# A decoder block on one core: the order of TensorE's work around h's last transposes, head 0's scores and the last output parts

**Profile.** How to read it: one execution, slowest core, us unless ns; L and a number is a source line. 1 busy time by engine, 2 the same in 40 slices (tenths; PEclk the granted TensorE clock), 3 DMA queues, 4 the chain that set the end, 5 groups by cost and what they waited for, 6 DMA issues and landing times.

```text
span 456.9 us, 6405 instructions
## 1 busy us (share of the span) xinstructions
PE 452.3 (99%) x2306; PEld 385.3 (84%) x2306; DVE 345.9 (76%) x470; ACT 255.5 (56%) x313; POOL 11.6 (3%) x19
## 2 busy tenths in 40 slices
PE   8999999999999999999999999999999999999997
PEld 7888888888888888888888888888888888888885
DVE  4789674686764689868567569989988988988874
ACT  6887654746555554355334537667655656655631
POOL 1000130000000000000000030000000000000000
PEclk9999999999999999999999999999999999999999
DMA  8997755425255434456685245246555555556002
GB/s 260 336 333 255 300 184 184 179 98 184 93 184 185 181 134 160 170 185 230 235 323 184 88 184 212 76 185 220 229 184 186 181 189 197 178 194 216 37 1 92
DMA packets 14993, 84.76 MB, mean 186 GB/s; under 512 B 1664, under 2 KB 2048, under 8 KB 5632
## 3 DMA queue, kind: packets, MB, share of 16 engines
q1 hardware_dynamic: 14832, 84.39, 51.3%
q10 hardware_dynamic: 144, 0.14, 0.1%
HBM read 83.47 MB, written 1.05 MB: 185 GB/s over the span
## 4 chain that ended last, share of the span: by engine, by line
PE 93%; DVE 2%; DMA 2%; SPq 1%; ACT 1%; issue 0%
PE bank L908 27%; PE bank L889 15%; PE bank L890 15%; PE bank L891 15%; PE bank L910 14%; DMA raw<-stream 2%; PE bank L958 1%; PE bank L1067 1%; PE bank L999 1%; PE bank L990 1%; PE bank L1015 1%; SPq L230 1%; DVE qkv L882 1%; PE bank L1007 1%; DVE gates L588 0%; SPq L234 0%
## 5 line engine op out<-in xcount | busy, mean ns | idle before, releaser
L552 DVE TENSOR_TENSOR w_lo<-raw,w_hi 128x2048 fp32r<-128x2048 f32 x73 | 166.7, 2289 | 41.0 <-ACT w_hi L310 40.7
L310 ACT ACTIVATE w_hi<-raw 128x2048 fp32r<-128x2048 f32 x73 | 139.1, 1914 | 36.2 <-PE bank L891 32.4
L908 PE MATMUL bank<-acts,w_hi 128*128 128x512 f32 x544 | 136.8, 393 | 0.0
L889 PE MATMUL bank<-w_hi,acts 128*128 128x512 f32 x312 | 123.7, 397 | 0.0
L890 PE MATMUL bank<-w_lo,acts 128*128 128x512 f32 x312 | 121.7, 390 | 0.0
L891 PE MATMUL bank<-w_hi,acts 128*128 128x512 f32 x312 | 121.7, 390 | 0.0
L908 PEld LDWEIGHTS bank<-acts,w_hi 128*128 128x128 f32 x544 | 98.3, 189 | 18.1 <-DVE acts L791 0.2
L910 PEld LDWEIGHTS bank<-acts,w_lo 128*128 128x128 f32 x544 | 74.5, 190 | 5.5
L910 PE MATMUL bank<-acts,w_lo 128*128 128x256 f32 x544 | 76.1, 282 | 0.0
L891 PEld LDWEIGHTS bank<-w_hi,acts 128*128 128x128 f32 x312 | 58.6, 188 | 12.5
L889 PEld LDWEIGHTS bank<-w_hi,acts 128*128 128x128 f32 x312 | 58.7, 188 | 11.2
(11 more groups left out here) (101 smaller groups left out, 295.0 us busy)
## 6 DMA issues: line engine op xcount, KB each, us to landing
raw<-stream SPq DMA_DIRECT2D x73, 1024.0 KB, 4.8
raw<-stream SPq DMA_DIRECT2D x16, 256.0 KB, 7.4
x_tok<-x SPq DMA_DIRECT2D x4, 256.0 KB, 5.8
out<-qkv SPq DMA_DIRECT2D x4, 256.0 KB, 2.1
qkv<-xT SPq DMA_DIRECT2D x3, 256.0 KB, 6.8
qkv<-norm_ffn SPq DMA_DIRECT2D x1, 512.0 KB, 8.2
qkv<-xT ACTq DMA_DIRECT2D x1, 132.0 KB, 3.6
qkv<-xT SPq DMA_DIRECT2D x1, 128.0 KB, 5.6
```

Of the source, the lines that this page charges most:

```text
L310: act.activation(w_hi[:, slot, :], raw[:, slot, :], ACT.Copy).then_inc(hi_ready, 1)
L552: dve.tensor_tensor(w_lo[:, slot, :], raw[:, slot, :], w_hi[:, slot, :].bitcast(F32), ALU.subtract).then_inc(lo_ready, 1)
L889: pe.matmul(out_, st(0), mv(0), start=start, stop=False)
L908: pe.matmul(pair[:, a, :], weight_tile(0, k), operand(k, slice(0, 2 * SEQ)), start=k == 0, stop=False)
```

**Starting point.**

- time, median of 3: 459.22 us (458.67 to 460.29)
- the profiled execution: 458.81 us, span 456.9 us
- TensorE (PE) busy: 452.3 us (99%)
- VectorE (DVE) busy: 345.9 us (76%)
- ScalarE (ACT) busy: 255.5 us (56%)
- TensorE's granted clock: 1.0
- TensorE's waits from 60 us to the end: before L999 (head 1) 0.4 us, before L1067 (h's last quarter) 0.3 us, before L908 0.2 us
- slices 24 to 38 of 40, VectorE busy: 80 to 90% and more
- output stores: 4 of 256 KB, 2.1 us each from issue to landing

**Reference program.**

```python
xn  = rmsnorm(x, norm_mix)                 # x: 256 tokens x 1024
z   = xn @ w_in                            # [B_A | C_A | X_A | Q | K | V | G_A | G_B], 8 x 1024 columns
a   = (B_A * causal_dwconv3(C_A * X_A)) @ w_out_a
b   = attention(qknorm(Q), qknorm(K), V) @ w_out_b      # 8 heads of 128, causal, 256 tokens in one block
h   = x + (sigmoid(G_A) * a + sigmoid(G_B) * b) @ w_o
hn  = rmsnorm(h, norm_ffn)
g, u = causal_dwconv3(hn @ w_up) + bias    # 2 x 2816 columns
out = h + (silu(g) * u) @ w_down
```

**Modification.** Three places. (1) The last section of the down products: the four output parts were closed together, all with the second half of the hidden pair last. Now the first two parts are closed, then the third by itself, then the fourth in two pieces of 256 columns that have banks of their own; what the fourth part's bank held is added to x_tok by VectorE ahead of that. The last store is issued from ScalarE's queue. The loop over pairs runs one time less, with its last turn written out. (2) Around h's last transposes: the first halves of both tiles of the first up unit stand ahead of `turn_h(3)`, and the first halves of the second up unit's tiles follow it, ahead of the first unit's second halves; three of the banks are others. (3) Head 0's scores stand after three of the unit's four k tiles, not after two.

```diff
-        r_ps = {"x": banks[5], "h": banks[0]}
+        r_ps = {"x": banks[5], "h": banks[2]}
+        h_banks = [banks[4], banks[5], banks[0], banks[1]]
+        piece_banks = banks[0:3] + banks[4:6]
...
+OUT_PIECES = [(t, c * HALF, (c + 1) * HALF) for t, c in OUT_PARTS[:3]] + [(1, HALF, HALF + HALF // 2), (1, HALF + HALF // 2, D)]
...
@@ ScalarE, at its end
+            t, a, b = OUT_PIECES[-1]
+            act.wait_ge(out_ready, len(OUT_PIECES))
+            act.dma_start(out[t * P:(t + 1) * P, a:b], out_tok[:, t, a:b]).then_inc(out_stored, 16)
...
@@ VectorE, at its end
-            for n, (t, c) in enumerate(OUT_PARTS):
-                part = slice(c * HALF, (c + 1) * HALF)
+            dve.wait_ge(weights_used, U_FFN + 3 * PAIRS - 1)
+            dve.tensor_tensor(x_tok[:, 1, HALF:], zb[3][:], x_tok[:, 1, HALF:], ALU.add).then_inc(part_added, 1)
+            for n, (t, a, b) in enumerate(OUT_PIECES):
                 dve.wait_ge(down_ready, n + 1)
-                dve.tensor_tensor(out_tok[:, t, part], zb[2 * t + c][:], x_tok[:, t, part], ALU.add).then_inc(out_ready, 1)
+                if n == 3:
+                    dve.wait_ge(part_added, 1)
+                dve.tensor_tensor(out_tok[:, t, a:b], piece_banks[n][:, 0:b - a], x_tok[:, t, a:b], ALU.add).then_inc(out_ready, 1)
...
@@ TensorE
                 if u < HEADS:
-                    gate_half(u, 0)
+                    gate_tiles(u, 0, 2 if u else 3)
                     scores(u)
...
             feature_tile(0, 0, up_pairs[0], 1, half=0)
+            feature_tile(0, 1, up_pairs[0], 1, half=0)
             turn_h(3)
-            feature_tile(0, 1, up_pairs[0], 1, half=0)
+            pe.wait_ge(lo_ready, U_FFN + 2)
+            feature_tile(1, 0, up_pairs[1], 1, half=0)
+            feature_tile(1, 1, up_pairs[1], 1, half=0)
             pe.wait_ge(hT_ready, 4)
             feature_tile(0, 0, up_pairs[0], 1, half=1)
             feature_tile(0, 1, up_pairs[0], 1, half=1).then_inc(weights_used, 1)
             pe.wait_ge(h_added, 1)
             broadcast("h", 2)
-            pe.wait_ge(lo_ready, U_FFN + 2)
-            feature_tile(1, 0, up_pairs[1], 1)
-            feature_tile(1, 1, up_pairs[1], 1).then_inc(weights_used, 1)
+            feature_tile(1, 0, up_pairs[1], 1, half=1)
+            feature_tile(1, 1, up_pairs[1], 1, half=1).then_inc(weights_used, 1)
...
-            for kk in range(2):
-                pe.wait_ge(s_ready, PAIRS + kk)
-                for t, c in OUT_PARTS:
-                    last = down_part(3, kk, t, c, 2, False, kk == 1)
-                    if kk:
-                        last.then_inc(down_ready, 1)
+            j = PAIRS - 1
+            up(0, 1, j * 3 + (U_FFN + 1), j * 2 - 1)
+            up(1, 2, j * 3 + (U_FFN + 2), j * 2)
+            down(j * 3 + (U_FFN + 3), j, close=OUT_PARTS[-1])
+            def down_piece(kk, n):
+                t, a, b = OUT_PIECES[n]
+                last = three_pass(piece_banks[n][:, 0:b - a], lambda h: acts[:, 0, 2 + kk, h, t * P:(t + 1) * P],
+                                  lambda h: weights(h, 3)[:, kk * D + a:kk * D + b], n >= 3 and kk == 0, kk == 1)
+                if kk:
+                    last.then_inc(down_ready, 1)
+            pe.wait_ge(s_ready, PAIRS)
+            down_piece(0, 0)
+            down_piece(0, 1)
+            pe.wait_ge(s_ready, PAIRS + 1)
+            down_piece(1, 0)
+            down_piece(1, 1)
+            pe.wait_ge(up_taken, 2 * PAIRS - 1)
+            for n in range(2, len(OUT_PIECES)):
+                down_piece(0, n)
+                down_piece(1, n)
```

More of the change, by code:

```diff
@@ L195, in build @@
         silu_ready, s_product, s_hi, s_ready = sem("silu_ready"), sem("s_product"), sem("s_hi"), sem("s_ready")
-        down_ready, out_ready = sem("down_ready"), sem("out_ready")
+        down_ready, part_added, out_ready = sem("down_ready"), sem("part_added"), sem("out_ready")
         def quarter(part, k, c):
@@ L266, in _ @@
                     load_ffn(slot, unit_at(j * 3 + (U_FFN - 1 + n)), j * 3 + (U_FFN - 2 + n))
-            for n, (t, c) in enumerate(OUT_PARTS):
-                part = slice(c * HALF, (c + 1) * HALF)
+            for n, (t, a, b) in enumerate(OUT_PIECES[:-1]):
                 sp.wait_ge(out_ready, n + 1)
-                sp.dma_start(out[t * P:(t + 1) * P, part], out_tok[:, t, part]).then_inc(out_stored, 16)
-            sp.wait_ge(out_stored, 16 * len(OUT_PARTS))
+                sp.dma_start(out[t * P:(t + 1) * P, a:b], out_tok[:, t, a:b]).then_inc(out_stored, 16)
+            sp.wait_ge(out_stored, 16 * len(OUT_PIECES))
         @block.gpsimd
@@ L457, in hT_hi_part @@
                 act.wait_ge(h_turned, b + 1)
-                act.activation(acts[:, 1, 4 * c:4 * c + 4, 0, t * P:(t + 1) * P], tb[b][:].rearrange("p (k t) -> p k t", k=4),
+                act.activation(acts[:, 1, 4 * c:4 * c + 4, 0, t * P:(t + 1) * P], h_banks[b][:].rearrange("p (k t) -> p k t", k=4),
                                ACT.Copy).then_inc(hT_hi, 1)
@@ L790, in hT_lo_part @@
                 dve.wait_ge(hT_hi, b + 1)
-                dve.tensor_tensor(acts[:, 1, 4 * c:4 * c + 4, 1, t * P:(t + 1) * P], tb[b][:].rearrange("p (k t) -> p k t", k=4),
+                dve.tensor_tensor(acts[:, 1, 4 * c:4 * c + 4, 1, t * P:(t + 1) * P], h_banks[b][:].rearrange("p (k t) -> p k t", k=4),
                                   acts[:, 1, 4 * c:4 * c + 4, 0, t * P:(t + 1) * P].bitcast(F32), ALU.subtract).then_inc(hT_ready, 1)
@@ L1017, in weigh_values, with gate_tiles @@
                           stop=True).then_inc(o_ready, 1)
-            def gate_half(u, half):
+            def gate_tiles(u, first, last_tile):
                 c, kh = u % 4 // 2, u % 2
-                for k in range(4 * kh + 2 * half, 4 * kh + 2 * half + 2):
+                for k in range(4 * kh + first, 4 * kh + last_tile):
                     for t in range(TT):
@@ L1046, in _ @@
                     turn_probs(u - 1)
-                last = gate_half(u, 1) if u < HEADS else feature_tile(slot, 1, feature_banks(n), 2)
+                last = gate_tiles(u, 2 if u else 3, 4) if u < HEADS else feature_tile(slot, 1, feature_banks(n), 2)
                 last.then_inc(weights_used, 1)
@@ L1061, in _, with turn_tokens @@
                 feature_section(i, U_X, 2)
-            def turn_tokens(b, tokens, added, turned):
+            def turn_tokens(b, bank, tokens, added, turned):
                 c, t = divmod(b, 2)
@@ L1066, in turn_tokens @@
                 for k in range(4):
-                    ins = pe.transpose(tb[b][:, k * P:(k + 1) * P], tokens[:, t, (4 * c + k) * P:(4 * c + k + 1) * P], ident[:])
+                    ins = pe.transpose(bank[:, k * P:(k + 1) * P], tokens[:, t, (4 * c + k) * P:(4 * c + k + 1) * P], ident[:])
                 ins.then_inc(turned, 1)
@@ L1079, in branch_half @@
                     if region == 1 and c and kh == 0:
-                        turn_tokens(0, m_tok, m_sum, m_turned)
-                        turn_tokens(1, m_tok, m_sum, m_turned)
+                        turn_tokens(0, tb[0], m_tok, m_sum, m_turned)
+                        turn_tokens(1, tb[1], m_tok, m_sum, m_turned)
             pe.wait_ge(branch_split, HEADS)
@@ L1091, in turn_h @@
             def turn_h(b):
-                turn_tokens(b, hg_tok, hg_ready, h_turned)
+                turn_tokens(b, h_banks[b], hg_tok, hg_ready, h_turned)
             def wo_half(b, kh):
@@ L1108, in _ @@
                 wo_half(b, 0)
-                turn_tokens(2 + b, m_tok, m_sum, m_turned)
+                turn_tokens(2 + b, tb[2 + b], m_tok, m_sum, m_turned)
             wo_half(0, 1)
@@ L1143, in down_part, with down @@
                                   lambda h: weights(h, slot)[:, kk * D + c * HALF:kk * D + (c + 1) * HALF], start, stop)
-            def down(split, pairs, start=False):
+            def down(split, pairs, start=False, close=None):
                 pe.wait_ge(lo_ready, split)
@@ L1149, in down @@
                     for kk in range(2):
-                        last = down_part(0, kk, t, c, 0, start and kk == 0, False)
+                        last = down_part(0, kk, t, c, 0, start and kk == 0, kk == 1 and (t, c) == close)
                 last.then_inc(weights_used, 1)
@@ L1157, in _ @@
             down(U_FFN + 5, 1, start=True)
-            with pe.Fori(2, PAIRS) as j:
+            with pe.Fori(2, PAIRS - 1) as j:
                 up(0, 1, j * 3 + (U_FFN + 1), j * 2 - 1)
```

**Forecast.** The prediction took TensorE, with work on 99% of the span, to bound the kernel. Its terms, +1.5 + 0 - 0.45 = about +1.0 us, gave 460.2 us, range 459.2 to 461.0.

**After the run.** New time over old: 1.0024, so close to no change.

| | before | after |
|---|---|---|
| time, median of 22 | 458.62 us (457.93 to 460.29) | 459.71 us (459.14 to 460.43) |
| ratio | 1 | 1.0024, 95% interval 1.0017 to 1.0030 |
| the profiled execution | 458.81 us, span 456.9 us | 459.33 us, span 457.4 us |
| TensorE's weight loads waited, at h's last quarter | 0.34 + 0.22 us | 0 |
| ... for the up result's bank, and for the first down unit | 0 | 0.94 + 1.16 us |

The change made the kernel slower by 1.1 us. The two profiled spans are only 0.5 us apart, because the profiled execution of the kernel after was already 0.68 us ahead when h's last quarter was added (268.76 against 269.44), a lead that it had before head 0's scores.

What follows compares the result with a forecast made beforehand.

Steps and rivals of the forecast that it cites:

- VectorE's chain, and not TensorE's idle time, sets what this reordering is worth: Around h's last transposes: VectorE's work behind the row copy delays the first down unit, 1.5 us later despite TensorE's removed wait.
- the row's copy comes 1.8 us later: At h's broadcast: one more half unit, some 2.8 us of matmuls, ahead of it delays VectorE's copy by about 1.8 us.
- nothing on VectorE absorbs the delay: From the row copy to the first pair's last product: VectorE works in order and dense, with 0.30 us idle.
- the first down unit had 0.3 us of slack: At the first down unit: its product ended at 292.81, it started at 293.11, so 1.8 - 0.3 = 1.5 us later.
- one new wait: At the first down unit: TensorE starts it 1.5 us later, the removed wait being lost in the new one.
- moving head 0's scores gives nothing: At head 0's scores: the wait on qkT is before head 1's scores, for ScalarE, so the move was expected to give 0.
- the end gives 0.45 us: At the tail: shorter last add and smaller last store, less the cost of more matmuls, were to give -0.45 us.
- Two of its terms: At the tail: 128 KB leaving about 0.3 us sooner than 256 KB, and more but shorter matmuls costing about 0.1 us.
- The sum: Whole kernel: +1.5 around h's last transposes, 0 for head 0's scores, -0.45 at the tail, about +1.0 us.

**Why the prediction was right, and which of its steps were not.**

The main cause of the outcome: the new order around h's last transposes makes VectorE's work up to the first hidden pair late, and that work had hardly any slack. It begins with the copy of the row of 1/rms: TensorE's broadcast of that row started 8.62 us after h's last add, before 6.45, the copy came 1.85 us later (9.27 us after that add, before 7.42), and the first down matmul came 1.50 us later. With this part of the change alone the kernel took 460.15 us against 458.37.

- That VectorE's chain, and not TensorE's idle time, sets what this reordering is worth: right. The two old waits of TensorE around h's last transposes, 0.34 and 0.22 us, are gone, and two of 0.94 and 1.16 us came. The chain of waits runs over VectorE from 278.0 to 293.8 us, where it ran over TensorE before. With two of VectorE's instructions exchanged, TensorE's program left as it was, the kernel took 458.92 us and the first down matmul came 0.80 us sooner.
- That the row's copy comes 1.8 us later, because the broadcast stands behind one more half unit: right, it was 1.85, and the copy did wait 0.71 us for the broadcast. With the transposes alone moved back to their old place, the broadcast left late, the copy waited 2.11 us for it and the kernel took 460.03 us against 458.51: the late broadcast is enough for the whole delay.
- What the prediction did not see is a second hold on the same copy, hidden behind the first. The transposes stand half a tile later, which makes ScalarE's copy of them, its next weight split, and so VectorE's split ahead of the row's copy, 1.05 us later. With the broadcast alone moved forward (by 1.4 us) the copy was still 1.05 us late and the kernel took 458.88 us against 458.51. With both moved the copy was back in its place (7.43 us) and the kernel took 458.31 against 458.37.
- The Trainium skill, "PSUM — Partial Sum Buffer", section "Engine vs sequencer instructions", says that the queues of ScalarE and VectorE are strictly first in, first out. The trace agrees: the high part of VectorE's next unit was ready at 276.80 us (273.09 + 3.71), and VectorE, free from 277.31 on, began its split only at 278.49, behind the copy that waited for the broadcast. With the copy and this split exchanged, VectorE's two splits ran back to back.
- That nothing on VectorE absorbs the delay and that the first down unit had 0.3 us of slack, which leaves 1.8 - 0.3 us: the sum was right, 1.5 us predicted and 1.50 measured, with two small errors that cancel. The product that the unit needs came 1.65 us later and not 1.85, as VectorE's one idle time of 0.30 us took up 0.2. The 0.30 us between the product's end and the matmul's start gave only 0.15, since 0.15 us still lie between them (293.78 to 293.93).
- That there would be one new wait: there are two. TensorE stops 0.94 us before the third up unit already, since VectorE hasn't taken the first unit's result, and then 1.16 us at the down unit. The sum isn't changed by it, because VectorE's product sets when the down unit starts: the two waits together, 2.10 us, less the 0.56 us that went, are the 1.5 us (2.10 - 0.56 = 1.54). With the row's copy behind the split the first of them went and the second stayed at 1.2 us, and the down unit was 0.70 us late.
- That moving head 0's scores gives nothing: the trace shows no gain. The wait before head 1's scores was 0.42 us and is 0.44. That weight load starts at 82.03 us, before at 82.71, the same 0.68 us ahead as h's last add; no run moved these scores alone.
- That the end gives 0.45 us: 14.27 us from the last down unit in the pair sequence to the end became 13.85, so 0.42. Two of its terms were each a little too large and cancel. The last add took 0.26 us less, as predicted; from its end to the end of the span it was 0.21 us less (2.47 to 2.26) in place of 0.3 for the smaller store; and the matmuls cost 0.05 in place of 0.1 (TensorE's last matmul starts 0.18 us later, the add follows it 0.13 us sooner). By the times alone (458.21 against 458.37 us with this part alone, ratio 0.9987 to 1.0005) it can't be told from zero.
- The sum: +1.50 - 0.42 = +1.08 us by the stages; predicted +1.0, measured 459.71 - 458.62 = +1.09. That the total comes so close is in part luck, as the small errors named above cancel.

**What to carry to other kernels.**

The engine that is busy 99% of the time shows a wait of 0.34 us, and the cure for it moved two of its products, a transpose and a broadcast, that other engines needed: before TensorE's work is reordered, look at which of its results starts a dense stretch on another engine and how much slack is left where that stretch ends. The Trainium skill, "Perfetto Trace Analysis", section "Optimization Strategy", advises to find the gaps of the bounding engine and to make what they wait for start sooner or finish faster. Here the gaps were closed in a third way, by other work put into them, and 0.56 us of closed gaps cost 2.10 us of new ones. Where two inputs hold one instruction, the trace here named only the later one (0.71 us for the broadcast). Bringing the later one forward gained 0.80 of 1.85 us, up to where the other held; bringing the earlier one forward gained nothing.

**What the runs showed that was not expected.**

Two delays met at one copy, 1.85 us by the late broadcast and 1.05 us by the late transposes, and they did not add up: the copy started behind the later of the two. With the transposes alone back in place the kernel was no faster (1.0030 against 1.0024, intervals that overlap), and in the profiles the first down matmul came 0.35 us later, as TensorE's wait of 0.34 us came back. And with the copy back in its old place the first down unit was still 0.30 us late, by way of ScalarE: the copy out of the first up unit's bank stood ahead of a weight split in its queue.
